# Router, first gathers and step 0 between a mixer and a mixture of experts: order of the work changed

**Trace summary.** One profiled execution on the slowest core, in us unless ns is written; L12 is line 12 of the kernel. 1 busy time (PEld: TensorE's weight loads), 2 busy tenths in 40 slices (PEclk: granted clock), 3 DMA queues, 4 the chain that ended last, 5 costly groups with the idle time before them and its releaser, 6 DMA issues.

```text
span 868.6 us, 12616 instructions
## 1 busy us (share of the span) xinstructions
PE 793.2 (91%) x4974; PEld 530.6 (61%) x4974; DVE 339.7 (39%) x530; ACT 245.1 (28%) x363; POOL 71.9 (8%) x43
## 2 busy tenths in 40 slices
PE   1999998999999999799999999999999999798663
PEld 1999986999998987554454545455454545343221
DVE  5456848547455675742122222212222221111104
ACT  2345535776553432311111111111111111111000
POOL 1010003001345071000000000000000000000000
PEclk9999998999999999699999999999999999899888
DMA  9974453262424247969999999999999999999994
GB/s 317 289 246 159 143 191 101 97 195 98 144 100 146 82 162 259 418 224 404 415 412 415 412 413 413 413 417 411 414 412 411 413 412 413 385 398 394 416 379 182
DMA packets 77326, 263.27 MB, mean 303 GB/s; under 512 B 11232, under 2 KB 12128, under 8 KB 68832
## 3 DMA queue, kind: packets, MB, share of 16 engines
q1 hardware_dynamic: 71360, 256.53, 77.1%
q10 hardware_dynamic: 5920, 6.08, 2.5%
HBM read 260.48 MB, written 2.10 MB: 302 GB/s over the span
## 4 chain that ended last, share of the span: by engine, by line
PE 77%; DVE 7%; DMA 6%; SPq 4%; ACT 2%; issue 2%; POOL 2%; DVEq 0%; ACTq 0%; POOLq 0%
PE ps L919 21%; PE ps L543 14%; PE ps L1003 10%; PE ps L898 6%; PE ps L928 5%; PE ps L533 4%; DMA gu<-in_w_e_up 3%; PE ps L790 3%; PE ps L809 2%; SPq L410 2%; PE ps L822 2%; SPq L424 2%; PE ps L700 2%; DMA rawL<-in_w_in 2%; DMA dn<-in_w_e_down 1%
## 5 line engine op out<-in xcount | busy, mean ns | idle before, releaser
L919 PE MATMUL ps<-gu,xg 128*64 128x512 f32 (+1 forms) x1088 | 206.4, 627 | 21.7 <-DMA gu<-in_w_e_up 21.7
L919 PEld LDWEIGHTS ps<-gu,xg 128*64 128x64 f32 (+1 forms) x1088 | 64.4, 132 | 158.0 <-issue 154.9
L543 PE MATMUL ps<-aT,whi 128*128 128x256 f32 x800 | 152.6, 289 | 3.9 <-DVE aT L1421 3.9
L543 PEld LDWEIGHTS ps<-aT,whi 128*128 128x128 f32 x800 | 129.2, 196 | 5.6 <-DVE aT L1421 4.3
L1396 DVE TENSOR_TENSOR wlo<-rawL,whi 128x2048 fp32r<-128x2048 f32 x43 | 99.7, 2320 | 55.2 <-ACT whi L1077 55.1
L543 PE MATMUL ps<-aT,wlo 128*128 128x256 f32 x400 | 114.7, 287 | 0.0
L1003 PE MATMUL ps<-dn,hidT 128*64 128x512 f32 (+1 forms) x544 | 102.4, 597 | 4.3 <-DMA dn<-in_w_e_down 3.7
L1847 DVE SCALAR_TENSOR_TENSOR hid<-ps,small,sil 128x256 f32<-128x256 f32 x28 | 13.6, 485 | 211.7 <-ACT sil L1307 211.7
L1077 ACT CAST whi<-rawL 128x2048 fp32r<-128x2048 f32 x43 | 81.8, 1907 | 40.0 <-DMA rawL<-in_w_in 17.4
L543 PEld LDWEIGHTS ps<-aT,wlo 128*128 128x128 f32 x400 | 78.5, 196 | 0.0
L1307 ACT ACTIVATE sil<-ps 128x256 f32<-128x256 f32 x28 | 10.7, 383 | 219.6 <-PE ps L919 219.6
(11 more groups left out here) (255 smaller groups left out, 827.4 us busy)
## 6 DMA issues: line engine op xcount, KB each, us to landing
gu<-in_w_e_gate SPq DMA_DIRECT2D x128, 512.0 KB, 10.2
gu<-in_w_e_up SPq DMA_DIRECT2D x128, 512.0 KB, 11.7
dn<-in_w_e_down SPq DMA_DIRECT2D x60, 1024.0 KB, 10.8
rawL<-in_w_in SPq DMA_DIRECT2D x36, 512.0 KB, 5.7
rawL<-in_w_gate SPq DMA_DIRECT2D x32, 512.0 KB, 4.3
rawL<-in_w_out SPq DMA_DIRECT2D x8, 512.0 KB, 4.4
dn<-in_w_e_down SPq DMA_DIRECT2D x8, 512.0 KB, 13.4
rawL<-in_w_br_diff SPq DMA_DIRECT2D x4, 512.0 KB, 4.0
```

What stands on the lines that cost most here:

```text
L543: last = mm(ps[:, bank, off:off + TOKENS], wv[w][:, k, c0:c0 + P], aT[:, a, 4 * half + k, :], start=first, stop=half == 1 and k == 3 and ( ...
L919: last = mm(ps[c:c + w, G_BANK, :].rearrange("p (j c) -> p j c", j=2), xg[r // 2][:, 4 * h + k, (r % 2) * P + c:(r % 2) * P + c + w], gu[x ...
```

**Starting point.**

| what | before |
|---|---|
| median of 3 runs | 871.18 us |
| the profiled execution's own time | 870.75 us |
| span of its trace | 868.6 us |
| TensorE busy | 793.2 us (91%) |
| VectorE busy | 339.7 us (39%) |
| ScalarE busy | 245.1 us (28%) |
| mean DMA rate | 303 GB/s |
| one half of `gate_up` in step 0 (line 919, x16) | 3.58 us |
| one gather of two chunks in step 0 (line 898, x8) | 0.95 us |
| one step of the loop | 15.1 us |

**Reference program.**

```python
h = layer_norm(x, ln_in_g, ln_in_b)
m = mixer(h, ...)                       # four branches, gates, then merged @ w_out
h = layer_norm(ALPHA * h + m, ln1_g, ln1_b)
f = moe(h, ...)
h = layer_norm(ALPHA * h + f, ln2_g, ln2_b)

def moe(h, w_router, router_bias, w_e_gate, w_e_up, w_e_down, w_s_gate, w_s_up, w_s_down):
    xt = h.reshape(b * t, d)            # 256 tokens x 1024, all in float32
    scores = jax.nn.sigmoid((xt @ w_router).astype(jnp.float32))     # 64 experts in 8 groups
    biased = scores + router_bias
    # the best 4 groups by the sum of their top 2, the best 8 experts in them,
    # weights: their scores, normalised, times 2.5 -> combine (256 x 64)
    routed = sum over experts of
        ((silu(xt @ w_e_gate[e]) * (xt @ w_e_up[e])) * combine[:, e]) @ w_e_down[e]
    shared = (silu(xt @ w_s_gate) * (xt @ w_s_up)) @ w_s_down
    return routed + shared
```

**Modification.** The last two blocks of the output projection are reordered, so that both do tile 0 before either does tile 1. The first normalisation runs tile by tile. The transposes of each tile go as soon as it is ready, and the first three of eight chunks of the shared expert's tile 0 are put between them; the other five come after the logits (before, tile 1 of the shared expert came whole after the logits). The logits are computed with the router's weights stationary, even chunks in TensorE's columns 0 to 63 and odd chunks in columns 64 to 127; the two partial sums are copied to SBUF and a constant, `fold`, adds and transposes them. The split of h1 into high and low parts is done per tile and at another place of both queues. The shared expert's weights are loaded ahead of the fixed experts'. In the first step, `put_in_order` and the first half of `gate_up` come ahead of the fourth gather.

```diff
+    slot = np.concatenate([np.tile(np.concatenate([np.arange(96.0) + 1.0, rank, cap, weight, order]), (P, 1)), *own, col, np.tile(np.eye(64), (2, 1))], 1)
...
+    fold = slot_no[:, 371:435]
+    shared_hid = m.at(r_gnd, "shared_hid", [P, NT, HID])
...
                 load_down(slice(2 * q + x, 2 * q + x + 1), q, x)
 
 
-        sp.wait_ge(S["lo_done"], NM)
-        load_fixed(0)
         sp.wait_ge(S["br_read"], 12)
         for j, name in enumerate(("w_s_gate", "w_s_up")):
             sp.dma_start(ws_gu[:, j].rearrange("p k c -> p (k c)"),
                          A[name][0].rearrange("(p k) c -> p (k c)", k=KD)).then_inc(S["ws_gu_landed"], 16)
+        sp.wait_ge(S["lo_done"], NM)
+        load_fixed(0)
         sp.wait_ge(S["pe_used"], NM)
         sp.dma_start(ws_dn[:].rearrange("p j c -> p (j c)"),
                      A["w_s_down"][0].rearrange("(p j) c -> p (j c)", j=2)).then_inc(S["ws_dn_landed"], 16)
...
+        def project_out(c, t):
             n = N_PROJ + N_BR + c
             pe.wait_ge(S["lo_done"], n + 1)
             pe.wait_ge(S["mg_lo"], c + 1)
             wv = [split_part(i, n % 3).rearrange("p (k c) -> p k c", k=2) for i in range(2)]
-            for t in range(NT):
-                for half in range(2):
-                    for k in range(2):
-                        for a, w in PASSES:
-                            last = mm(ps[:, 2 * t + half, :], aT[:, a, 2 * c + k, t * P:(t + 1) * P],
-                                      wv[w][:, k, half * 512:(half + 1) * 512],
-                                      start=c == 0 and k == 0 and (a, w) == PASSES[0],
-                                      stop=c == N_OUT - 1 and k == 1 and (a, w) == PASSES[-1], skip_group_check=True)
-                if c == N_OUT - 1 and t == 0:
-                    last.then_inc(S["out_first"], 1)
-            last.then_inc(S["pe_used"], 1)
-
-
-        turn(zz, S["h_ready"], S["h_turned"], NT)
+            for half in range(2):
+                for k in range(2):
+                    for a, w in PASSES:
+                        last = mm(ps[:, 2 * t + half, :], aT[:, a, 2 * c + k, t * P:(t + 1) * P],
+                                  wv[w][:, k, half * 512:(half + 1) * 512],
+                                  start=c == 0 and k == 0 and (a, w) == PASSES[0],
+                                  stop=c == N_OUT - 1 and k == 1 and (a, w) == PASSES[-1], skip_group_check=True)
+            return last
+
+        for c in range(N_OUT - 2):
+            project_out(c, 0)
+            project_out(c, 1).then_inc(S["pe_used"], 1)
+        project_out(N_OUT - 2, 0)
+        project_out(N_OUT - 1, 0).then_inc(S["out_first"], 1)
+        project_out(N_OUT - 2, 1).then_inc(S["pe_used"], 1)
+        project_out(N_OUT - 1, 1).then_inc(S["pe_used"], 1)
...
+        def shared_gate_up(t, bank, ks):
+            for k in ks:
+                last = mm(ps[:, bank, :].rearrange("p (j c) -> p j c", j=2), h1T[:, k, t * P:(t + 1) * P], ws_gu[:, :, k, :],
+                          start=k == 0, stop=k == KD - 1)
+            return last
+
+        turn(zz, 0, S["h_ready"], S["h_turned"], NT)
+        pe.wait_ge(S["h1T_act"], 1)
+        pe.wait_ge(S["ws_gu_landed"], 32)
+        shared_gate_up(0, X_BANK, range(0, 3))
+        turn(zz, 1, S["h_ready"], S["h_turned"], NT)
         pe.wait_ge(S["router_landed"], 80)
         pe.wait_ge(S["h1T_act"], NT)
-        pe.wait_ge(S["h1T_dve"], NT)
+        pe.wait_ge(S["h1T_dve"], 1)
+        for i in range(KD // 2):
+            for x in range(2):
+                last = mm(ps[64 * x:64 * x + 64, 4, 0:TOKENS], wr[:, 2 * i + x, :], h1T[:, 2 * i + x, :], start=i == 0, stop=i == KD // 2 - 1)
+        last.then_inc(S["half_logits"], 1)
+        pe.wait_ge(S["halves_copied"], 1)
         for t in range(NT):
-            for k in range(KD):
-                last = mm(ps[:, 6, t * 64:(t + 1) * 64], h1T[:, k, t * P:(t + 1) * P], wr[:, k, :], start=k == 0, stop=k == KD - 1)
+            last = mm(ps[:, 6, t * 64:(t + 1) * 64], halves[:, t * P:(t + 1) * P], fold, start=True, stop=True)
         last.then_inc(S["logits"], 1)
-        pe.wait_ge(S["ws_gu_landed"], 32)
-        dense_gate_up(1, ws_gu).then_inc(S["sh_gate_up"], 1)
+        shared_gate_up(0, X_BANK, range(3, KD)).then_inc(S["sh_gate_up"], 1)
 
         pe.wait_ge(S["mask_ready"], 1)
         pe.wait_ge(S["out_read"], NT)
...
@@ -944,15 +964,21 @@
             last = isinstance(q, int) and q == STEPS - 1
             if not first:
                 pe.wait_ge(S["pair_hid"], q)
-            if r % 2 == 0:
+            if first:
+                pe.wait_ge(S["fill_act"], 1)
+                pe.wait_ge(S["fill_dve"], 1)
+            elif r % 2 == 0:
                 pe.wait_ge(S["fill_act"], q + 2)
                 pe.wait_ge(S["fill_dve"], q + 2)
             for k, n in fills:
                 pe.wait_ge(gu_landed[k][0], n * 64)
             gate_up(r, 0, kind)
             if first:
+                gather(0, 3, FIRST_BANKS[3])
                 pe.wait_ge(S["wc_lo"], 1)
                 sum_weights(0, 0, PAIR).then_inc(S["weights_summed"], 1)
+                pe.wait_ge(S["fill_act"], 2)
+                pe.wait_ge(S["fill_dve"], 2)
             if last:
                 add_input()
             for k, n in fills:
...
         pe.wait_ge(S["sel_ready"], 1)
-        pe.wait_ge(S["h1s_lo"], 1)
+        pe.wait_ge(S["h1s_lo"], NT)
         pe.wait_ge(S["ident_ready"], 1)
         pe.wait_ge(S["scores_ready"], 1)
         for kk in range(2):
             gather(0, kk, FIRST_BANKS[kk])
         turn_by_expert()
         pe.wait_ge(S["sh_hid"], 1)
-        for kk in range(2, 4):
-            gather(0, kk, FIRST_BANKS[kk])
+        gather(0, 2, FIRST_BANKS[2])
         put_in_order()
 
         step(0, 0, fills_of(0), first=True)
...
+        def split_high(t):
+            nc.scalar.copy(h1s[:, 0, t], zz[:, t].rearrange("p (c k) -> p k c", k=KD)).then_inc(S["h1s_hi"], 1)
+
         act.wait_ge(S["pe_used"], NM)
-        for t in range(NT):
-            act.wait_ge(S["h_turned"], NT + t + 1)
-            nc.scalar.copy(h1T[:, 0:4, t * P:(t + 1) * P],
-                           ps[:, 4 + 2 * t, :].rearrange("p (k c) -> p k c", k=4)).then_inc(S["h1T_act"], 1)
-        nc.scalar.copy(h1s[:, 0], zz[:].rearrange("p t (c k) -> p t k c", k=KD)).then_inc(S["h1s_hi"], 1)
-        nc.scalar.copy(ident_r[:], ident[:]).then_inc(S["ident_ready"], 1)
+        act.wait_ge(S["h_turned"], NT + 1)
+        for b in range(2):
+            last = nc.scalar.copy(h1T[:, 4 * b:4 * b + 4, 0:P], ps[:, 4 + b, :].rearrange("p (k c) -> p k c", k=4))
+        last.then_inc(S["h1T_act"], 1)
+        split_high(0)
+        act.wait_ge(S["h_turned"], NT + 2)
+        nc.scalar.copy(h1T[:, 0:4, P:TOKENS], ps[:, 6, :].rearrange("p (k c) -> p k c", k=4)).then_inc(S["h1T_act"], 1)
+        split_high(1)
+        act.wait_ge(S["half_logits"], 1)
+        nc.scalar.copy(halves, ps[:, 4, 0:TOKENS]).then_inc(S["halves_copied"], 1)
         act.wait_ge(S["logits"], 1)
         A_(tk[:, 0:128], ps[:, 6, 0:128], ACT.Sigmoid).then_inc(S["scores_ready"], 1)
-
...
-        def layer_norm(src, dst, gb, landed, landed_count, ready, waits=None):
+        def layer_norm(src, dst, gb, landed, landed_count, ready, waits=None, tiles=range(NT)):
...
+            for t in tiles:
                 if waits:
...
-        layer_norm(zz, zz, ln1b, S["ln1_landed"], 32, S["h_ready"], mixed)
+        def split_low(t):
+            dve.wait_ge(S["h1s_hi"], t + 1)
+            V.tensor_tensor(h1s[:, 1, t], zz[:, t].rearrange("p (c k) -> p k c", k=KD), h1s[:, 0, t].bitcast(F32), ALU.subtract).then_inc(S["h1s_lo"], 1)
+
         for t in range(NT):
-            dve.wait_ge(S["h_turned"], NT + t + 1)
-            V.tensor_copy(h1T[:, 4:8, t * P:(t + 1) * P],
-                          ps[:, 5 + 2 * t, :].rearrange("p (k c) -> p k c", k=4)).then_inc(S["h1T_dve"], 1)
-        dve.wait_ge(S["h1s_hi"], 1)
+            layer_norm(zz, zz, ln1b, S["ln1_landed"], 32, S["h_ready"], mixed, (t,))
+        split_low(0)
+        dve.wait_ge(S["h_turned"], 2 * NT)
+        V.tensor_copy(h1T[:, 4:8, P:TOKENS], ps[:, 7, :].rearrange("p (k c) -> p k c", k=4)).then_inc(S["h1T_dve"], 1)
+
+        split_low(1)
         V.tensor_scalar(ident_a[:], ident[:], ALPHA, None, ALU.mult).then_inc(S["scaled_ident"], 1)
-        V.tensor_tensor(h1s[:, 1], zz[:].rearrange("p t (c k) -> p t k c", k=KD), h1s[:, 0].bitcast(F32), ALU.subtract).then_inc(S["h1s_lo"], 1)
-
         dve.wait_ge(S["router_landed"], 80)
         dve.wait_ge(S["scores_ready"], 1)
         sc = tk[:, 0:128].rearrange("p (t e) -> p t e", t=NT)
...
             dve.wait_ge(S["gathered"], count)
             V.tensor_copy(xg[group][:, 2 * kk:2 * kk + 2, :].rearrange("p k s -> p (k s)"), ps[:, bank, :]).then_inc(S["fill_dve"], 1)
 
-        for kk in (1, 3):
-            fill_low(kk + 1, 0, kk, FIRST_BANKS[kk])
-
-
+        fill_low(2, 0, 1, FIRST_BANKS[1])
         weights_low()
```

(58 more changed lines are left out.)

**Forecast.** The stretch between mixer and experts was taken as bound by latency. Selection 6.0 us sooner less 0.45 us in step 0 gives about 5.6 us; 871.2 - 5.6 = 865.6 us, range 862.8 to 868.4.

**Outcome.** The kernel now needs 0.88% less time.

The changed kernel takes 864.06 us (median of 4, 863.64 to 864.86) against 871.63 us for the kernel before beside it; the ratio is 0.9912, 95% interval 0.9896 to 0.9928. So it is 7.6 us faster, where 5.6 us was forecast. The profiled execution has a span of 861.4 us against 868.6 us.

The account below looks back on a forecast made before the run.

Parts of the forecast that it names:

- First step: Before the logits: swapped blocks free tokens 0 to 127 2.7 us sooner, logits start 0.3 to 0.5 us sooner.
- Second step: Router logits: 16 matmuls in two column halves, copy and fold take 3.3 to 4.5 us for 7.06, gaining 3.5 us.
- Third step: First selection: three chunks run in the gap, mask alone releases the ranks, 2.6 us less 0.4 us; selection 6.0 us sooner.
- The rival to the forecast: Gathers and step 0: TensorE's clock stays at 0.50, costing some 9 us, ending at 875 us; chance of slower 0.04.
- Fourth step: Step 0: second half waits for moved gather's copy, about 0.45 us lost; remaining shift, about 5.6 us, reaches the end.

**Why the prediction was right or wrong.**

The direction and the range were right (865.6 us forecast, 862.8 to 868.4, 864.06 us measured); the gain was 7.6 us where 5.6 us was forecast. No step of the sum came out exactly, and that the total lies within 2 us is partly luck: the forecast was 1.6 us short on how much sooner the first selection would be, and its sum left out the low clock at the gathers and priced the loss in step 0 too low, which works the other way.

**The main cause.** The gain comes from the weights of the chosen experts, whose loading starts 6.5 us sooner (378.94 us for 385.47 us in the traces) since the first selection matrix is complete 8.2 us sooner. Of these, 0.67 us lie ahead of the change: the output projection started at 322.82 instead of 323.49 us. That is a difference between executions, as in the six other traces of kernels with the change it started between 321.84 and 323.63 us. From 400 to 720 us the loading then runs at 413 GB/s in both kernels. From the first chosen load to the landing of the last weights it is 467.9 us before and 467.2 us after, so the gain at the start is still there at the end. That this stream sets the end is shown by the run that only held the first such load back, from 378.94 to 386.61 us: TensorE's steps stayed within 0.2 us until 720 us, still 4.5 us ahead of the kernel before, and yet the kernel took 870.99 us, 6.9 us more, and was as slow as the one before (ratio 1.0002, 0.9988 to 1.0016). TensorE was never delayed with the stream left alone, so what its pace is worth by itself is not shown.

**First step: the second tile's normalisation about where it was, logits 0.3 to 0.5 us sooner. Wrong, too small.** The logits started 1.95 us sooner, 1.3 us without the 0.67 us above. The two powers on GpSimd were priced at up to 1.56 us; the profile's spans there are rough (0.56 and 1.56 us in the kernel before), and after the change they took 0.57 us each. The larger miss is what else hangs on the swap of the last two projection blocks. The swap was priced at one group of twelve matmuls, 2.7 us. With the swap alone undone the logits began 3.6 us later, and the kernel took 869.32 us, 5.3 us more: TensorE then idles 3.98 us instead of 1.26 us before the first transposes, its clock falls, and the three chunks in the gap take 5.39 us instead of 2.84 us, ahead of the second tile's transposes.

**Second step: the logits in 3.3 to 4.5 us for 7.06, a gain of 3.5 us. Right in kind, a little too small.** From the first matmul to the start of the sigmoid it was 3.11 us, a gain of nearly 4 us; the halves themselves took 1.96 us. Part of that gain is the clock: at the low level, in the run with all of the shared tile's chunks behind the logits, the same halves took 3.70 us. With the logits computed as before, in the changed kernel, the stretch took 5.59 us and the kernel 867.03 us, 3.0 us more, so the halves are worth 2.5 us of their own. Their sixteen instructions come to 0.12 us each, while one with the same moving size on the full array took 0.24 to 0.26 us in the run with TensorE's idle spells filled: two column halves run side by side. The Trainium skill, page "TensorE: Matmul & The Clock Gate", Part 3, states that tiles with different positions in the array overlap. The trace agrees.

**Third step: only the mask releases the ranks; selection 6.0 us sooner. Right in kind, too small in sum.** The mask was done at 364.21 us and the ranks began at 364.26 us. The selection came 8.2 us sooner, 7.6 us without the difference ahead of the change; the excess of 1.6 us is 0.9 us from the first step and 0.5 us from the second, and the rest is small. With all eight chunks behind the logits the kernel took 867.94 us, 3.9 us more: the clock was 0.50 again in front of the logits, the halves took 3.70 us, and the shared tile held the ranks until 368.27 us.

**The rival to the forecast, that the low clock lasts through the gathers and step 0 and costs 9 us. It came in part.** The granted clock was 0.67 and 0.64 from 365 to 375 us, the gathers took 3.78 us instead of 2.18 us, but step 0 ran at full clock. The price was 2.6 us at the first chosen load, as the run with TensorE's idle spells filled by matmuls of no use shows (that load went 2.56 us sooner); the kernel took 863.30 us, 0.8 us less, which is not clear of noise.

**Fourth step: 0.45 us lost in step 0, and TensorE's lead of 5.6 us reaches the end one for one. Wrong in its mechanism.** TensorE came into the loop only 4.7 us ahead, as it lost 1.7 us at the slow gathers and 1.7 us at the moved gather and the wait for its copy (0.78 us of it idle). If its pace decided, the kernel would have gained less than forecast; it gained more. The forecast had seen the DMA engines busy at 99% and more, but its sum followed TensorE. What reached the end was the lead of the weight stream, 6.5 us at its start. The reordering of step 0, where the second half of gate_up waits for the moved gather's copy and the first half frees its weight buffers sooner, is worth nothing that can be measured: with it undone the kernel took 863.98 us, 0.1 us less.

**What stays open.** In megabytes moved the lead was 5.2 us at 400 us and 7.2 us at the last weights (846.13 for 853.34 us). Part of the growth can be seen: after the first long wait for weights of four experts each, the same 64 gate_up matmuls took 9.81 us in the kernel before and 8.68 us after (5.04 and 3.64 us). Buffers released later make the next loads later, and from 720 to 800 us the rate was 396 GB/s before and 404 GB/s after. How much a microsecond at the start is worth at the end was not constant: the run with the old order of the blocks was 3.1 us behind by 400 us and 5.4 us at the last weights, the one with the first load held back 6.4 and 6.6 us, the one with all eight chunks behind the logits only 1.2 us and then 3.6 us. Over all eight traces it is 465.8 to 469.8 us from the first chosen load to the last weights, and what sets these 4 us stays open; the traces show the granted clock between 0.50 and 1.00 after each long wait, at other places in each kernel. The parts undone one at a time cost 5.3, 3.9 and 3.0 us, in sum 12.2 us, more than the 7.6 us of all together. They share one clock, so undoing one can also lengthen the others, as the halves' 3.70 us without the chunks in the gap show.

**What to carry to other kernels.**

Where two resources are both busy all the time in a loop, ask which of them pays in the end: delay one alone and look at the end, not at the loop. Here a stream of weights 6.4 us behind left no mark on TensorE for 330 us. Work moved into an idle gap can be worth more than its own time when it keeps the clock up. When the gap is so long that the clock is already down, the work can run on into what follows: with the blocks in the old order the three chunks held the next transposes up by 1.4 us. So price an idle gap of a few microseconds with the clock behind it.

**What the runs showed of the hardware that was not expected.**

The granted clock of TensorE falls through short idle spells too: with 1.66 and 1.68 us idle and 1.6 us of small matmuls between them its means were 0.67 and 0.64 in the two windows of 5 us from 365 to 375 us, and with the spells filled by matmuls of no use it stayed at 1.00. After one idle spell of 3.98 us and eight transposes, six instructions took 5.39 us instead of 2.84. And what the clock gives early can be lost late: the last sixteen matmuls of down took 1.97 us in five of the traces and 2.42, 3.40 and 3.48 us in three others (all eight chunks behind the logits, the logits as before, the idle spells filled). The last weights landed at another moment in each; why the clock was low in these three is not shown.
